# Two fused transformer layers on one core: smaller first loads, a deferred transpose, paired matmuls in the MLP's first half, pooling sums moved

## The edit

x is loaded and transposed in eight pieces of 256 columns instead of four of 512; the first weight sub-block is loaded and split by halves. The last residual chunks (res_T3) are transposed after the MLP's first sub-block, into a bank of G. The MLP's first product uses gemm_pair, with blocks alternating between S and G; its two halves are added on VectorE, which also applies relu and square. The second product takes S first, then G. The pooling sums, written in place over u, and the pooling matmuls go to later slots.

```diff
-stage("P1", -1, "x_T0", P=2, A=2, D=2)
-for _k in range(1, 4):
-    stage("P1", 2 * _k - 2, f"x_T{_k}", P=2, A=2, D=2)
+for _k in range(8):
+    stage("P1", max(-1, _k - 2), f"x_T{_k}", P=1, A=1, D=1)
...
-    stage("P2", 8 * _j + 7, f"up{_j}", A=1, D=1)
+    stage("P2", 8 * _j + 7, f"up{_j}", A=1, D=2)
...
     stage("P3", _s + 3, f"win_M{_g}", D=3)
-    if _g == 3:
-        stage("P3", 42, "pool_0", D=3)
     stage("P3", _s + 5, f"win_S{_g}", P=1, A=1, D=1)
-    if _g == 3:
-        stage("P3", 43, "pool_1", D=4)
     stage("P3", _s + 6, f"win_V{_g}", P=1, D=1)
-stage("P3", 45, "pool_2", D=5)
-stage("P3", 46, "pool_3", D=6)
+stage("P3", 45, "pool_0", D=3)
+stage("P3", 46, "pool_1", D=4)
+stage("P3", 47, "pool_2", D=5)
 stage("P3", 47, "inb5", A=1)
-stage("P3", 48, "pool_W", P=1, A=1, D=1)
+stage("P3", 49, "pool_3", D=6)
 stage("P3", 50, "ya0", A=1, D=2)
+stage("P3", 53, "pool_W", P=1, A=1, D=1)
...
+        def turn_bank(name, k):
+            if name.startswith("x_T"):
+                return S[:, int(name[-1]) % 3, :]
+            return G[:, 1, k, :] if name == "res_T3" else S[:, k % 4, :]
...
+        right = x_nf[:, :, :].rearrange("p a (c q) -> p (a c) q", q=TOK)
+        def halves_of(four, k):
+            banks = S[:, :, :] if four is S else G[:, :, :, :].rearrange("p a b q -> p (a b) q")
+            return banks[:, :, TOK * k:TOK * (k + 1)]
...
             def load_x(k):
-                sp.dma_start(x[:, :, NW * k:NW * (k + 1)], t["x"][:, NW * k:NW * (k + 1)]
+                sp.dma_start(x[:, :, TOK * k:TOK * (k + 1)], t["x"][:, TOK * k:TOK * (k + 1)]
...
-                    if phase == "P1" and s in (1, 3, 5):
-                        load_x((s + 1) // 2)
+                    if phase == "P1" and s == 0:
+                        sp.dma_start(raw[:, 0, 0, 0:n], t[w][row0:row0 + P, col:col + n]).then_inc(first_in, 16)
+                        sp.dma_start(raw[:, 0, 1, 0:n], t[w][row0 + P:row0 + 2 * P, col:col + n]).then_inc(raw_in[0], 16)
+                        continue
+                    if phase == "P1" and s < 8:
+                        load_x(s)
...
                 elif phase == "P2":
+                    if i == 0 and local == 1:
+                        turn_chunks("res_T3", cols(x), list(range(12, 16)))
                     loop_waits(phase, local, i)
                     b, p = local // 8, local % 8
-                    gemm(s, loop, slot, ("Y" if b < 4 else "X", SUB * p, (b + 1) % 2, NW, p == 0, p == 7), 4 if b < 4 else 0)
+                    if b < 4:
+                        gemm_pair(s, loop, slot, "Y", SUB * p, (S_BANKS, G_BANKS)[b % 2], p == 0, p == 7)
+                    else:
+                        gemm(s, loop, slot, ("X", SUB * p, O_BANK[b - 4], NW, p == 0, p == 7))
...
                 elif name[:2] == "up":        # ScalarE
-                    nc.scalar.activation(hid[:, :, :], G[:, (b + 1) % 2, :, :], ACT.Relu).then_inc(act_side, 1)
+                    nc.scalar.activation(right[:, :, :], halves_of((S, G)[b % 2], 1), ACT.Copy).then_inc(act_side, 1)
                 elif name[:3] == "hid":
+                    act.wait_ge(dve_side, done("D", f"up{b}", i))
...
                 elif name[:2] == "up":        # VectorE
-                    nc.vector.tensor_tensor(hid[:, :, :], hid[:, :, :], hid[:, :, :], ALU.mult).then_inc(dve_side, 1)
+                    nc.vector.tensor_tensor(right[:, :, :], halves_of((S, G)[int(name[2:]) % 2], 0), right[:, :, :],
+                                            ALU.add).then_inc(dve_side, 1)
+                    dve.wait_ge(dve_side, step("D", name, 1, i))
+                    nc.vector.scalar_tensor_tensor(chunked(hid), right[:, :, :], 0.0, right[:, :, :],
+                                                   ALU.max, ALU.mult).then_inc(dve_side, 1)
```

More of the change, by code:

```diff
@@ L436, in program @@
         probs2, at2 = put("probs2", at2, [P, 4, TOK])
-        w_grp, at3 = put("w_grp", X_AT, [P, 4, 2, PGW])
-        pl_T, at3 = put("pl_T", at3, [P, 8, TOK])
+        w_grp, _ = put("w_grp", X_AT + 16 * KB, [P, 4, 2, PGW])
         assert at2 <= X_AT + 32 * KB
@@ L481, in program @@
         SIDE = dict(P=pe_side, A=act_side, D=dve_side, G=pool_side)
-        x_in = [sem(f"x_in{k}") for k in range(4)]
+        x_in = [sem(f"x_in{k}") for k in range(8)]
+        first_in, first_hi, first_lo = sem("first_in"), sem("first_hi"), sem("first_lo")
         ident_in, vecs_in, gate_out, gate_in = (sem(n) for n in ("ident_in", "vecs_in", "gate_out", "gate_in"))
@@ L505, in walk @@
                 for name in BY_SLOT.get((phase, -1), []):
+                    if name == "x_T1" and first:
+                        main(0, None, 0)
                     stages(name, None)
                 if at0 == 0:
-                    for s in range(first):
+                    for s in range(min(first, 1), first):
                         main(s, None, s)
@@ L511, in walk @@
                     for s in range(n):
+                        here = BY_SLOT.get((phase, s), [])
+                        for name in here:
+                            if name.startswith("x_T") and ahead:
+                                stages(name, None)
                         if at0 + s + ahead < SUBS:
                             main(at0 + s + ahead, None, at0 + s + ahead)
-                        for name in BY_SLOT.get((phase, s), []):
-                            stages(name, None)
+                        for name in here:
+                            if not (name.startswith("x_T") and ahead):
+                                stages(name, None)
                 elif phase in unrolled:
@@ L549, in x_chunks @@
             k = int(name[-1])
-            return list(range(4 * k, 4 * k + 4))
+            return [2 * k, 2 * k + 1]
         def mix_chunks(name):
@@ L643, in gemm @@
                 lhs, c0, bank, n, first, last = row_
-                pe.wait_ge(lo_ready, count(s, loop, 1))
+                if s == 0 and loop is None:
+                    pe.wait_ge(first_lo, 1)
+                else:
+                    pe.wait_ge(lo_ready, count(s, loop, 1))
                 hi, lo = OPER[lhs]
@@ L665, in gemm @@
                 for c in range(SUB):
+                    if s == 0 and loop is None and c == 1:
+                        pe.wait_ge(lo_ready, 1)
                     for tt in tts:
@@ L700, in _ @@
             for k in range(8):
-                need("P1", k, "D", step("D", f"x_T{k // 2}", k % 2 + 1))
+                need("P1", k, "D", done("D", f"x_T{k}"))
             for b in range(2, 11):
@@ L725, in loop_waits @@
                     b = s // 8
[L726 to L733, removed]
+                    if s == 0:
+                        pe.wait_ge(dve_side, step("D", "down1", 2, i - 1) if i else done("D", "res_T2"))
+                    if i == 0 and s in (6, 7):
+                        pe.wait_ge(dve_side, step("D", "res_T3", s - 5))
+                    if s == 8:
+                        pe.wait_ge(dve_side, step("D", "down3", 2, i - 1) if i else done("D", "res_T3"))
+                    if s in (16, 24, 32, 48):
+                        pe.wait_ge(dve_side, step("D", f"up{0 if s == 16 else 1 if s == 24 else 2 if s == 32 else 3}", 1, i))
                     if b == 4 and s % 2 == 0:
                         pe.wait_ge(dve_side, done("D", f"hid{(s % 8) // 2}", i))
-                    if b in (6, 7) and s % 8 == 0:
-                        pe.wait_ge(dve_side, step("D", f"down{b - 6}", 2, i))
                 else:
@@ L776, in turn_chunks @@
             def turn_chunks(name, src, chunks, i=None, gain=None):
-                enter(pe, name.replace("res_T", "out"), i)
+                if not name.startswith("x_T"):
+                    enter(pe, name.replace("res_T", "out"), i)
+                elif int(name[-1]) >= 3:
+                    bank_before = f"x_T{int(name[-1]) - 3}"
+                    pe.wait_ge(act_side, done("A", bank_before))
+                    pe.wait_ge(dve_side, done("D", bank_before))
                 for k in range(len(chunks) // 2):
@@ L790, in turn_chunks @@
                         for tt in range(NT):
-                            ins = swap(S[:, k % 4, TOK * c + P * tt:TOK * c + P * (tt + 1)], f(tt))
+                            ins = swap(turn_bank(name, k)[:, TOK * c + P * tt:TOK * c + P * (tt + 1)], f(tt))
                     ins.then_inc(pe_side, 1)
@@ L807, in stages @@
             def stages(name, i):
-                if not BASE[name][2]["P"] or name == "o3_0":
+                if not BASE[name][2]["P"] or name in ("o3_0", "res_T3"):
                     return
@@ L830, in stages @@
                     pe.wait_ge(dve_side, step("D", "down2", 2, QUARTERS - 1))
-                    fold(G[:, 1, 0, 0:2 * KC], 0, 2 * KC)
+                    fold(G[:, 0, 0, 0:2 * KC], 0, 2 * KC)
                     for _ in range(WARM_UP[2]):
-                        nc.tensor.matmul(G[:, 1, 1, :], mats[:, C_ONES, :], norm_f[:, 0:NW], start=True, stop=True)
```

(32 more changed lines are left out.)

## What the kernel has to compute

```python
def first_block(x, ...):                       # x: 256 tokens x 2048 features
    h = rmsnorm(x, norm_mix)
    x = x + token_mixing(h, w_in, ...)         # three kinds of attention, then w_out
    h = rmsnorm(x, norm_mlp)
    x = x + jnp.square(jax.nn.relu(h @ w1)) @ w2   # 2048 -> 8192 -> 2048
    return rmsnorm(x, norm_final)

def hybrid_layer(x, c, ...):                   # the second layer
    shift, scale, gate = jnp.split(silu(c) @ w_ada + b_ada, 3)
    h = rmsnorm_2(x, pre_g) * (1.0 + scale) + shift
    q, k, v, gate_a, u, gate_p = jnp.split(h @ w_in, SPLIT_POINTS)
    y_a = windowed_gqa(q, k, v, rel_table, sink) * silu(gate_a)
    y_p = multiscale_pool(u, w_pool_grp, pool_scale) * silu(gate_p)   # window means minus the token
    g_a, g_p = jnp.split(sigmoid(h @ w_merge + b_merge), 2)
    merged = g_a * (y_a @ w_br_attn) + g_p * (y_p @ w_br_pool)
    return x + gate * rmsnorm_2(merged @ w_out, post_g)
```

## Where the time went without the edit

| | before |
|---|---|
| median of the runs | 1701.86 us (1700.69 to 1701.96) |
| the profiled execution | 1701.96 us, span 1700.1 us |
| TensorE matmuls | busy 1683.6 us, 99% |
| TensorE weight loads (overlapped) | busy 1498.9 us, 88% |
| VectorE, ScalarE, GpSimd | busy 1102.1, 824.8, 55.0 us |
| w_lo of a sub-block, VectorE, line 1292 | x576, mean 1245 ns |
| w_hi of a sub-block, ScalarE, line 1037 | x576, mean 1047 ns |
| chain that ended last | PE 98%, DVE 1% |
| DMA | 361.59 MB, mean 213 GB/s |

### One profiled run, no edit

How to read it: one execution, slowest core, us unless ns; L and a number is a source line. 1 busy time by engine, 2 the same in 40 slices (tenths; PEclk the granted TensorE clock), 3 DMA queues, 4 the chain that set the end, 5 groups by cost and what they waited for, 6 DMA issues and landing times.

```text
span 1700.1 us, 27493 instructions
## 1 busy us (share of the span) xinstructions
PE 1683.6 (99%) x10393; PEld 1498.9 (88%) x10393; DVE 1102.1 (65%) x1115; ACT 824.8 (49%) x1081; POOL 55.0 (3%) x53
## 2 busy tenths in 40 slices
PE   9999999999999999999999999999999999999998
PEld 6888888889988998899988998799989988888886
DVE  4554546556777777777777777775565566757755
ACT  6555754554444444454454444444434444444443
POOL 1000000000000000000000000000000001101100
PEclk9999999999999999999999999999999999999999
DMA  8643545567777878767777777665556656565562
GB/s 303 199 148 115 186 139 162 165 205 265 262 250 257 278 272 273 253 233 278 276 249 257 269 256 257 210 221 165 164 159 177 190 183 195 178 199 172 196 206 86
DMA packets 170689, 361.59 MB, mean 213 GB/s; under 512 B 10907, under 2 KB 15579, under 8 KB 170336
## 3 DMA queue, kind: packets, MB, share of 16 engines
q1 hardware_dynamic: 168272, 352.24, 62.6%
q0 software_dynamic: 2032, 7.56, 1.3%
q10 hardware_dynamic: 288, 0.39, 0.1%
HBM read 358.00 MB, written 2.15 MB: 212 GB/s over the span
## 4 chain that ended last, share of the span: by engine, by line
PE 98%; DVE 1%; ACT 0%; issue 0%; DMA 0%; DVEq 0%; POOL 0%; SPq 0%; ACTq 0%
PE G L669 41%; PE G L652 32%; PE S L683 5%; PE G L683 5%; PE G L686 3%; PE S L686 3%; PE S L669 3%; PE S L639 2%; PE G L658 1%; PE S L1014 0%; PE S L1007 0%; PE S L994 0%; PE S L885 0%; DMA x_res<-in_x 0%; ACT probs L1143 0%
## 5 line engine op out<-in xcount | busy, mean ns | idle before, releaser
L1292 DVE TENSOR_TENSOR w_lo<-raw,w_hi 128x1024 fp32r<-128x1024 f32 (+2 forms) x576 | 708.2, 1245 | 466.2 <-ACT w_hi L1037 464.9
L1037 ACT ACTIVATE w_hi<-raw 128x1024 fp32r<-128x1024 f32 (+2 forms) x576 | 595.0, 1047 | 578.6 <-PE G L669 222.8
L669 PE MATMUL G<-w_hi,X_pair 128*128 128x512 f32 (+2 forms) x1984 | 607.0, 385 | 0.0
L652 PE MATMUL G<-Y_pair,w_hi 128*128 128x256 f32 x3136 | 555.9, 281 | 0.2 <-DVE Y_pair L1392 0.2
L652 PEld LDWEIGHTS G<-Y_pair,w_hi 128*128 128x128 f32 x3136 | 478.8, 188 | 3.1 <-issue 1.9
L652 PE MATMUL G<-Y_pair,w_lo 128*128 128x256 f32 x1568 | 437.2, 279 | 0.0
L669 PEld LDWEIGHTS G<-w_hi,X_pair 128*128 128x128 f32 x1984 | 368.7, 188 | 75.9 <-issue 3.6
L669 PE MATMUL G<-w_lo,X_pair 128*128 128x512 f32 (+2 forms) x992 | 379.5, 383 | 0.0
L652 PEld LDWEIGHTS G<-Y_pair,w_lo 128*128 128x128 f32 x1568 | 295.0, 188 | 0.0
L669 PEld LDWEIGHTS G<-w_lo,X_pair 128*128 128x128 f32 x992 | 186.5, 188 | 35.8 <-issue 0.7
L1305 DVE SCALAR_TENSOR_TENSOR ada_acc<-ada_w,c_silu,ada_acc 128x768 f32<-128x768 f32 x120 | 121.5, 1012 | 0.0
(11 more groups left out here) (296 smaller groups left out, 1243.0 us busy)
## 6 DMA issues: line engine op xcount, KB each, us to landing
raw<-in_w_in SPq DMA_DIRECT2D x144, 512.0 KB, 4.3
raw<-in_w_mlp_in SPq DMA_DIRECT2D x128, 512.0 KB, 5.4
raw<-in_w_mlp_out SPq DMA_DIRECT2D x128, 512.0 KB, 6.6
ada_w<-in_w_ada SPq DMA_DIRECT2D x64, 768.0 KB, 4.7
raw<-in_w_out SPq DMA_DIRECT2D x64, 512.0 KB, 4.3
raw<-in_w_merge SPq DMA_DIRECT2D x64, 512.0 KB, 4.3
raw<-in_w_branch_attn SPq DMA_DIRECT2D x16, 512.0 KB, 4.2
raw<-in_w_branch_pool SPq DMA_DIRECT2D x16, 512.0 KB, 5.7
```

The lines of the kernel that those rows point to most:

```text
L652: ins = nc.tensor.matmul(G[:, bank, j // 2, TOK * (j % 2):TOK * (j % 2 + 1)], w[:, s % SPLIT, c, cut], a[:, c0 + c, :], start=first and c ...
L669: ins = nc.tensor.matmul(token_bank(bank, tt)[:, 0:n], a[:, c0 + c, tok], w[:, s % SPLIT, c, 0:n], start=first and c == 0 and k == 0, stop ...
L1037: nc.scalar.activation(w_hi[:, s % SPLIT, :, 0:n], raw[:, k, :, 0:n], ACT.Copy).then_inc(hi_ready, 1)
L1292: nc.vector.tensor_tensor(w_lo[:, s % SPLIT, :, 0:n], raw[:, k, :, 0:n], w_hi[:, s % SPLIT, :, 0:n], ALU.subtract).then_inc(lo_ready, 1)
```

## Timing with the edit

Change in run time: -0.18%.

The changed kernel takes 1697.40 us (median of 18 runs, 1695.99 to 1701.40) against 1700.99 us (1699.82 to 1702.82) for the kernel before: 3.6 us less, with a ratio of 0.9982 over all runs and a 95% interval of 0.9975 to 0.9988. Forecast were 6.3 us less and 1695.5 us; the time lies in the range, but little more than half of the gain came. The forecast was counted from 1701.86 us, the median of three runs; over 18 runs the kernel before has 1700.99.

A forecast was written before the change was run, and what follows sets the result against it. Matmuls were taken to bound the whole span, the chain of waits being 98% TensorE. Terms of 3.3 + 0.8 + 1.1 + 1.1 = 6.3 us less gave 1695.5 us, range 1693.2 to 1698.4.

The forecast's parts named there:

- The MLP's first product: MLP's first half: the paired form takes each sub-block from 2.800 to 2.774 us, 3.3 us less in four turns.
- The last residual transposes behind the MLP's first sub-block: Ahead of the MLP: TensorE's 0.97 us idle for the last residual add goes behind one sub-block, 1.0 to 1.2 us less.
- ScalarE and VectorE to hold their lead: Behind the MLP's first sub-block: little of their lead is left after the moved transposes, but it was taken to hold.
- The extra VectorE pass at each of the 16 evictions: MLP's paired form: about 1.2 us each; if each stalls TensorE, 19.7 us come back, about 1715 us; held unlikely.
- The pooling stages: Second layer: moving them removes TensorE waits of 0.9 and 1.26 us, adds about 1 us; net 1.1 us less.
- 1 us of new wait by VectorE: Before the pooling matmuls: VectorE's sums, five splits and first gate product after the last window add about 1 us of wait.
- The start: Kernel start: TensorE idles 0.86 us for x; a half-size first piece should land before warm-up ends, about 0.8 us less.

The follow-up runs named there:

- the second one of the kernel before: The kernel before run again, unchanged, for a second profile; measured 1700.15 us.

## Review

### Why the prediction was half right

The main cause of the outcome is a gain of some 5.3 us in the MLP, ahead of it and in the pooling stages, less a loss of 1 us at the start, where 0.8 us of gain had been forecast. At the start a wait of 2.2 us, made by the finer pieces of x, took back most of what the earlier first product had won; TensorE was then still 0.55 us ahead of the kernel before (the matmuls of bias_tab begin at 30.28 us against 30.83). The low clock behind the wait cost another 1.5 us, and that is the net loss of 1 us. This account sets the changed kernel's trace against the second one of the kernel before:

| place on TensorE | before | after | so far | this part |
|---|---|---|---|---|
| window attention's transposes (P1) | 62.89 | 63.88 | +0.99 | +0.99 |
| second turn of the MLP | 565.19 | 564.92 | -0.27 | -1.26 |
| second layer, first transposes in the projections | 1113.26 | 1110.46 | -2.80 | -2.53 |
| merge begins | 1336.47 | 1332.11 | -4.36 | -1.56 |
| span | 1698.3 | 1694.2 | -4.1 | +0.3 |

- **The MLP's first product, forecast 3.3 us less.** The rate was right: 88.77 us a turn against 89.60, and three of the four turns gained it, 2.5 us. With each 512-column matmul split in two of 256, and all else as changed, the turn took 89.60 us again and the kernel 1700.9 us. The first turn gained nothing (89.67 us without the transposes in it, against 89.69): 0.54 us of it is the wait named next, and 0.3 to 0.4 us stay unexplained.
- **The last residual transposes behind the MLP's first sub-block, forecast 1.1 us less.** They gave 1.25 us. But the prediction took ScalarE and VectorE to hold their lead there, and they did not: ScalarE stood 4.91 us idle until these transposes came, then had to evict them and square the residual first, and TensorE waited 0.54 us for the next low part.
- **The extra VectorE pass at each of the 16 evictions, the way to 1715 us if each stalled TensorE.** It didn't happen: no wait at any of the 16 evictions, with VectorE busy for 1120.0 instead of 1102.1 us.
- **The pooling stages, forecast 1.1 us less.** With these stages put back the kernel took 1698.3 us, 0.9 us more than as changed, and the stretch 0.4 to 1.35 us more, by which of four executions with the moved stages it is set against (222.62 to 221.65 us, against 223.00). So the forecast is about right, and not resolved finer than that. The waits that remain there are 0.9 us (0.7 and 0.2), where 1 us of new wait by VectorE had been forecast; for the 0.7 the trace names no engine, so that it is VectorE's is not shown. The 1.56 us in the table is one such difference and carries the same spread.
- **The start, forecast 0.8 us less, and the step that failed.** The prediction priced only the idle time until the first piece of x lands, and stopped there. It put the rest of the start at nothing, and the start lost 1 us. It didn't follow the finer pieces to their end: with four pieces, one sub-block lay between the last transposes and bias_tab; with eight, none did, and bias_tab waits for every stage ahead of it. With bias_tab, a stage of four small matmuls, one slot later the kernel took 1694.85 us, 2.6 us less than as changed; with the wait filled by two dummy matmuls (four records in the trace) the clock stayed at full speed there, the stretch behind bias_tab took 1.5 us less, and the kernel took 1696.4 us, 1.0 us less. With the old start and the rest of the change it took 1696.1 us. So the finer start costs 1.3 us by the medians as it was made (1.1 by the traces), and with bias_tab moved it is 1.3 us better than the old start (1694.85 against 1696.14, ranges that don't overlap). The traces show only 0.2 us of that at the window attention's transposes (62.62 against 62.82), in an execution whose clock rose late; and the old start with bias_tab moved was not tried.
- The first product's start, 3.1 us earlier in the first pair of traces (8.29 against 11.41), would have misled. 0.6 us of it was one late rise of the clock: in the second profile of the kernel before the product began at 10.80 us instead of 11.41. Of the 2.5 us that are left, 0.55 stood at bias_tab, behind the wait of 2.2 us.

That the time fell into the range has some luck in it: the forecast was counted from a time 0.9 us above the later median, and the gain was 2.7 us short. The kernel is faster, as the whole interval of the ratio lies below 1; but 0.9980 lies inside it, so the runs don't say whether the gain is above 0.2% (the forecast gave 0.9 to faster and 0.06 to within 0.2%).

What stays open: moving bias_tab brought 2.6 us where 2.2 and 1.5 stood to be had; the new wait of 0.5 us for weights accounts for part of the rest. The changed kernel's median lies 1.4 us above its profiled execution, and the one profile doesn't show where. Its five runs with the lowest mean granted clock (0.994 and 0.995, against 0.997 and 0.998 in the others) took 1699.1 to 1701.4 us, so a part of the spread goes with the clock.

### What to carry to other kernels

When a load or a stage is cut into finer pieces, find the last piece and the first consumer that waits for all of them; the gain at the first piece can be paid back there. Price an idle gap of TensorE by its length and by the clock behind it, and if it can't be closed, try to fill it: here dummy matmuls that ended no wait brought 1.5 us by the traces and 1.0 by the medians. Before two traces are subtracted, compare each one's own time with its median, or take a second profile.

### What the runs showed of the hardware

With every operand in place, 32 sub-blocks of 24 fp32r matmuls, each of 256 columns with a weight load, take 89.60 us. The same columns in 16 matmuls, half of them of 512 and half of 256 columns, take 88.77: 0.026 us less in 2.8 for a sub-block.

The clock rises and falls at different times in different executions of the same start. It rose at 10.6 us in one profile of the kernel before and at 4.6 in the other. The Trainium skill ("TensorE: Matmul & The Clock Gate", Part 1: The HAM clock gate) calls the count of slow matmuls at a kernel's start "run-variable", and these two profiles agree. The 2.0 us wait for the norm at the head of the second layer is followed by the lower clock in three of the eight profiles and not in the others; the stretches of the first profile of before, of the second, and of the kernel with its wide matmuls split, where the low clock lasted longest:

```profile
1102.00:1107.00 5.00, 4.77 (x28) 0.66 0.00 0
1107.00:1112.00 5.00, 5.00 (x45) 1.00 0.30 83
```

```profile
1102.00:1107.00 5.00, 4.03 (x34) 1.00 0.00 0
1107.00:1112.00 5.00, 5.00 (x45) 1.00 0.34 107
```

```profile
1102.00:1107.00 5.00, 4.31 (x24) 0.66 0.01 2
1107.00:1112.00 5.00, 5.00 (x31) 0.66 0.25 53
```

The wait of 2.2 us ahead of bias_tab, by contrast, was followed by the half clock in all three profiles of kernels that had it, those as changed, with the wide matmuls split and with the pooling stages put back.
